# Attention in groups: the reciprocals of the softmax sums enter through the turn of the probabilities

**Trace summary.** The page is one execution under the profiler, slowest core; times in us unless marked ns, Lnnn a source line. Parts: engine busy times, 40 slices in busy tenths (PEclk is TensorE's granted clock), DMA queues, the critical chain, the costliest instruction groups (busy, mean ns, idle before and its releaser), DMA issues.

```text
span 2156.4 us, 41572 instructions
## 1 busy us (share of the span) xinstructions
PE 1963.2 (91%) x16842; PEld 1730.8 (80%) x16842; DVE 1187.9 (55%) x1809; ACT 1018.4 (47%) x1592; POOL 157.8 (7%) x151
## 2 busy tenths in 40 slices
PE   5998899888999999989888879999789998898997
PEld 4783588786778787868788779999779998778997
DVE  4421578644542343355356557656557655677654
ACT  5332467523441242253533346545656655357653
POOL 0000100001000000100234310000011001011000
PEclk9999899868999999999999999999999999899999
DMA  8330268431233333332200055665444655415653
GB/s 268 90 122 29 77 207 250 151 98 49 78 98 88 89 97 90 88 98 79 60 4 4 13 145 162 176 186 148 121 115 144 187 172 149 128 39 153 189 171 113
DMA packets 441803, 254.60 MB, mean 118 GB/s; under 512 B 10816, under 2 KB 440512, under 8 KB 441536
## 3 DMA queue, kind: packets, MB, share of 16 engines
q1 hardware_dynamic: 441664, 252.59, 40.3%
HBM read 251.51 MB, written 1.05 MB: 117 GB/s over the span
## 4 chain that ended last, share of the span: by engine, by line
PE 83%; DVE 10%; ACT 3%; issue 2%; DMA 1%; POOL 0%; DVEq 0%; ACTq 0%; SPq 0%; POOLq 0%
PE bank L380 20%; PE bank L382 20%; PE bank L381 20%; PE bank L372 4%; PE bank L590 2%; DVE weights_lo L330 2%; PE bank L591 2%; PE bank L1946 2%; ACT weights_hi L323 1%; PE bank L928 1%; PE bank L1155 1%; PE bank L1963 1%; PE bank L598 1%; DVE h L2566 1%; PE bank L1960 1%
## 5 line engine op out<-in xcount | busy, mean ns | idle before, releaser
L330 DVE TENSOR_TENSOR weights_lo<-ring,weights_hi 128x1024 fp32r<-128x1024 f32 x472 | 579.2, 1230 | 375.5 <-ACT weights_hi L323 370.6
L380 PE MATMUL bank<-x_hi,weights_hi 128*128 128x256 f32 (+1 forms) x2024 | 648.5, 320 | 71.3 <-DVE x_lo L523 19.5
L323 ACT ACTIVATE weights_hi<-ring 128x1024 fp32r<-128x1024 f32 x472 | 496.1, 1055 | 404.1 <-PE bank L382 378.6
L381 PE MATMUL bank<-x_lo,weights_hi 128*128 128x256 f32 (+1 forms) x2024 | 639.8, 316 | 0.0
L382 PE MATMUL bank<-x_hi,weights_lo 128*128 128x256 f32 (+1 forms) x2024 | 639.4, 316 | 0.0
L380 PEld LDWEIGHTS bank<-x_hi,weights_hi 128*128 128x128 f32 x2024 | 391.5, 193 | 106.8 <-issue 75.1
L381 PEld LDWEIGHTS bank<-x_lo,weights_hi 128*128 128x128 f32 x2024 | 391.6, 193 | 24.8 <-issue 1.4
L382 PEld LDWEIGHTS bank<-x_hi,weights_lo 128*128 128x128 f32 x2024 | 391.4, 193 | 23.1
L380 PE MATMUL bank<-hidden_hi,weights_hi 128*128 128x256 f32 (+1 forms) x864 | 273.0, 316 | 10.0 <-DVE hidden_lo L1490 6.8
L382 PE MATMUL bank<-hidden_hi,weights_lo 128*128 128x256 f32 (+1 forms) x864 | 272.3, 315 | 0.0
L381 PE MATMUL bank<-hidden_lo,weights_hi 128*128 128x256 f32 (+1 forms) x864 | 271.3, 314 | 0.0
(11 more groups left out here) (370 smaller groups left out, 2387.4 us busy)
## 6 DMA issues: line engine op xcount, KB each, us to landing
ring<-mlp_w SPq DMA_DIRECT2D x128, 512.0 KB, 4.0
ring<-ada_w SPq DMA_DIRECT2D x96, 512.0 KB, 4.7
ring<-w_ffn_in SPq DMA_DIRECT2D x88, 512.0 KB, 3.9
ring<-w_ffn_out SPq DMA_DIRECT2D x32, 512.0 KB, 3.9
ring<-gdn_w_in SPq DMA_DIRECT2D x24, 512.0 KB, 3.9
ring<-even_w_in SPq DMA_DIRECT2D x18, 512.0 KB, 4.3
ring<-w_out SPq DMA_DIRECT2D x16, 512.0 KB, 4.0
ring<-w_in_a SPq DMA_DIRECT2D x14, 512.0 KB, 3.8
```

The source lines that it names most:

```text
L323: nc.scalar.activation(w_hi[:, g % AHEAD, :], ring[:, g % RAW, :], ACT.Copy).then_inc(hi_done[g % AHEAD].sem, 1)
L330: nc.vector.tensor_tensor(w_lo[:, g % AHEAD, :], ring[:, g % RAW, :], w_hi[:, g % AHEAD, :].bitcast(F32), ALU.subtract).then_inc(lo_done[g ...
L380: pe.matmul(dst, lhs[0](k), rhs[0](k), start=start and k == 0, stop=False)
L381: pe.matmul(dst, lhs[0](k), rhs[1](k), start=False, stop=False)
```

**Starting point.**

| what | value |
|---|---|
| runs shown | 2153.6, 2156.18 and 2158.66 us; median 2156.18 us |
| the profiled execution | 2158.21 us, of which the span from first to last instruction is 2156.4 us |
| mean granted TensorE clock | 0.949 of full speed |
| busy share of PE / PEld / DVE / ACT / POOL | 91% / 80% / 55% / 47% / 7% |
| chain of work that ended last | PE 83%, DVE 10%, ACT 3%, issue 2%, DMA 1% |

**Task.**

```python
def memory_attention(q, mk, mv):
    bsz, seq = q.shape[0], q.shape[1]
    s = jnp.einsum("bshd,bmhd->bhsm", q, mk).astype(jnp.float32) * (HEAD_DIM ** -0.5)
    p = jax.nn.softmax(s, axis=-1).astype(mv.dtype)
    o = jnp.einsum("bhsm,bmhd->bshd", p, mv)
    return o.reshape(bsz, seq, MEM_WIDTH)

# sliding_window_attention_with_sinks, from its masked scores on:
    m = jnp.maximum(jnp.max(scores, axis=-1, keepdims=True), sink)
    e = jnp.exp(scores - m)
    probs = e / (jnp.sum(e, axis=-1, keepdims=True) + jnp.exp(sink - m))
    out = jnp.einsum("bnkgqc,bnckd->bnqkgd", probs.astype(v.dtype), vb)
```

**Patch.** The multiplication of the probabilities by the reciprocals (L2742) goes. DVE only makes the reciprocals and signals them on a new semaphore, `att_roots`. POOL makes for each head of the group a 128x128 diagonal matrix of the reciprocals, as one product of `ident` (repeated over the heads) with the reciprocals (repeated along the columns), in a part of the tile `a` that three groups use in turn, and signals `att_probs`. PE turns and scales in one: in place of the transpose stands a plain product of the probabilities, as stationary operand, with the head's diagonal. The exponentials stay unscaled in their room. DVE's wait for `att_probs` of group i-3 goes. POOL's loop now covers every group of both stages, so its list begins with the wait on `small` and with `mem_att_a`, ahead of the norms.

```diff
-        att_sinks = sig("att_sinks")
+        att_sinks, att_roots = sig("att_sinks"), sig("att_roots")
+                self.roots = att_roots.take(self.n)
+            def diagonal(self, i, x):
+                return a[:, i % 3, x * P:(x + 1) * P]
 # pe
-                                ins = pe.transpose(to[:, at:at + P], self.probs(j)[:, x, b * P:(b + 1) * P], ident)
+                                ins = pe.matmul(to[:, at:at + P], self.probs(j)[:, x, b * P:(b + 1) * P], self.diagonal(j, x), start=True, stop=True)
 # dve
-                        self.wait(dve, att_probs, i - 3)
-                        link(dve, nc.vector.reciprocal(self.small(j, 3), self.small(j, 2)))
-                        r = self.small(j, 3).rearrange("p (h o) -> p h o", o=1).broadcast_to((P, len(g["heads"]), g["nk"]))
-                        nc.vector.tensor_tensor(self.probs(j), self.probs(j), r, ALU.mult).then_inc(att_probs.sem, 1)
+                        nc.vector.reciprocal(self.small(j, 3), self.small(j, 2)).then_inc(att_roots.sem, 1)
             def pool(self, pool):
-                for i in self.sunk:
-                    self.wait(pool, att_turned, i - 3)
-                    nc.gpsimd.tensor_copy(self.wide(i)[:, :, self.groups[i]["nk"]], self.groups[i]["sinks"])\
-                        .then_inc(att_sinks.sem, 1)
+                for i in range(self.n + 1):
+                    if i in self.sunk:
+                        self.wait(pool, att_turned, i - 3)
+                        nc.gpsimd.tensor_copy(self.wide(i)[:, :, self.groups[i]["nk"]], self.groups[i]["sinks"])\
+                            .then_inc(att_sinks.sem, 1)
+                    j = i - 1
+                    if j >= 0:
+                        pool.wait_ge(att_roots.sem, self.roots + j + 1)
+                        self.wait(pool, att_turned, j - 3)
+                        n = len(self.groups[j]["heads"])
+                        r = self.small(j, 3).rearrange("p (h o) -> p h o", o=1).broadcast_to((P, n, P))
+                        to = a[:, j % 3, 0:n * P].rearrange("p (h k) -> p h k", h=n)
+                        each = ident.rearrange("p (o k) -> p o k", o=1).broadcast_to((P, n, P))
+                        nc.gpsimd.tensor_tensor(to, each, r, ALU.mult).then_inc(att_probs.sem, 1)
         def pool_second(pool):
+            pool.wait_ge(B["small"].sem, 4)
+            mem_att_a.pool(pool)
             for x in (post_a, ffn_a.pre, ffn_a.post, pre_kv):
                 x.norm.pool_add(pool)
-            pool.wait_ge(B["small"].sem, 4)
             att_b.pool(pool)
```

**Outcome.** New time over old: 1.0032, so close to no change.

The changed kernel takes 2163.37 us (median of 22 runs, 2158.66 to 2170.87), the kernel before 2157.41 us in the same comparison (22 runs, 2149.63 to 2164.2). The ratio is 1.0032, with a 95% interval of 1.0021 to 1.0043: 0.2% to 0.4% slower. Slower was forecast with the highest chance, by 5.2 us and to 2161.4 us; the medians differ by 6.0 us.

A forecast was written before the change was run, and what follows sets the result against it. TensorE bounds the kernel as a whole, VectorE by a hair att_b's steady part. Terms 1.7 + 4.4 = 6.1 us, less 0.9 for the clock, give +5.2 and 2161.4 us; range 2156 to 2166.

The forecast's parts named there:

- The bound before and its slack: att_b's steady part: VectorE sets 2.80 us a group, TensorE needs 2.66, so the slack is 0.14 us.
- Two rows a product: Turn on TensorE: four tiles go from 4 rows to 8, adding 0.46 us at full clock, 0.85 at half.
- Diagonals hidden: GpSimd in the steady part: a two-head diagonal takes 0.62 us and is ready with 0.6 us to spare.
- att_b: +4.4 us at an unchanged clock, up to 1.7 back: att_b: longer turns and late last diagonals add 4.4 us; an earlier clock rise gives back at most 1.7.
- the bound of 3.4 us: att_b: the clock rises at most some 3.4 us earlier, worth -1.7 us; the other bound is no change.
- mem_att_a: +1.7 us: mem_att_a: half-speed and later turns move the next projection from 1591.09 to 1592.8, 1.7 us more.
- credited 0.9 us: Clock term: the middle between no change and -1.7 us, taken as -0.9 us.
- summed 6.1: Both stages at an unchanged clock: 1.7 us in mem_att_a plus 4.4 us in att_b.
- The rise at once: Rival, both stages: new turns bring the full clock as soon as they begin, 8.5 us back, 2153.8 us; chance 0.14.
- VectorE's relief is real: Rival: a diagonal product is one row, TensorE stays at 2.66 us a group, -1 us, 2155.2 us; chance 0.05.
- GpSimd was no bound: Judges the rival that diagonals take 1.5 us and become the bound, +4 us beyond the forecast, 2165.4 us; chance 0.10.
- Four rows: Rival: each product takes four rows, 16 us more at full clock, 2177 us; chance 0.03.

The follow-up runs named there:

- relief_only: Changed kernel with its turn again a transpose with the identity, diagonals made but unused, so scaling left out; ratio 1.0011 against the kernel before.
- diag_twice: Changed kernel with GpSimd making each diagonal twice, one after the other; 2163.78 us in one run.
- turn_product: Kernel before with its turn a plain product with the identity in place of a transpose, VectorE still scaling; ratio 1.0035 against the kernel before.
- transpose_twice: Kernel before with each transpose made twice into the same place; ratio 1.0027 against the kernel before.
- diag_four: Changed kernel with GpSimd making each diagonal four times; 2191 us in one run.
- turn_rounded: Changed kernel with exponentials and diagonals written in the rounded 32-bit type, the turn one row a tile; ratio 1.0114 against the kernel before.

**Why the prediction was right.**

- *The bound before and its slack.* Right. VectorE set 2.80 us a group, TensorE needed 2.66: relief_only gave 2.66.
- *Two rows a product.* Right: 136 rows. The step was put at 0.115 us, so 0.46 us a turn of four; the turn grew from 0.59 to 1.09, by 0.50. So the price was a little low, and the group came to 3.16 instead of 3.12. At half clock the new turn takes 2.01 us (1579.30 to 1581.31) and not the 1.89 of the values product. The weight loads differ in the same sense, 192 ns for the turn's 128x128 operand and 137 ns for the values' 128x64 in the median; that they are the reason was not tested.
- *Diagonals hidden.* Right: 0.61 us (taken 0.62), 0.83 us for three heads (taken 0.83), 0.68 us to spare (taken 0.6). diag_twice, with 0.6 us more, puts the edge where the sum had it. The diagonals cost 0.3 us at att_b's end, as taken (against turn_product).
- *att_b: +4.4 us at an unchanged clock, up to 1.7 back.* It was +3.46, with 3.3 us less of half clock behind the first turn (7.9 for 11.2 us), worth 1.65; the bound of 3.4 us, for which the prediction shows no row, was reached. So the rows cost 5.1 us: 0.7 more than summed, of which the step in the steady part and the half-clock turns explain about half. The remainder isn't assigned.
- *mem_att_a: +1.7 us.* Here a term of the sum was missing: it was +3.65. The rise of the clock was held at its place, with a credit only for an earlier one. It came 3.3 us later after the first turn (9.2 for 5.9 us), which costs 1.64 us. The rows account for the remaining 2.0, the forecast's 1.7 with the dearer steps. The prediction's bounds allowed only an earlier rise.
- *The whole, and luck in it.* Behind the first turns the two stages had 17.1 us of low clock before, and 17.1 after. So the clock gave nothing back in all, where the prediction had credited 0.9 us, and the rows cost 7.1 us where it had summed 6.1. That is 5.2 against the stages' 7.1. That the errors stayed so small is in part luck: the clock moved by 1.65 us in one stage and by 1.64 in the other, in opposite senses, and only one of the two senses had been considered. The forecast of 2161.4 us is 2.0 below the 2163.37 measured; 1.2 of that is the median of the kernel before, 2157.41 in the comparison for 2156.18.
- *The rivals.* The rise at once didn't come, and in transpose_twice transposes did for the clock what products did. VectorE's relief is real only by 1.0 to 1.3 us and was not had, since the product took two rows. GpSimd was no bound. Four rows were not there.

Left open is why the eight-row turns end the low stretch of att_b 3.4 us sooner and that of mem_att_a 3.4 us later. It was so in both of the changed kernel's traces, in turn_product, transpose_twice and diag_twice, and in none of the three traces of the kernel before. But two traces show that the number of rows isn't all of it. relief_only had the late rise in mem_att_a once with four rows, where the clock had fallen earlier than elsewhere. And diag_four had 13.7 us in att_b with eight rows; there the first turn came 6.1 us after the fall, for 1.5 to 3.4 us in the others.

**What to carry to other kernels.**

Before relieving the busiest engine of a pipelined stage, add up what the next engine needs for a turn of the loop from starts that follow without a wait: the difference, here 0.14 us of the 0.69 removed, is all that the relief can bring. Work that "rides along for free" on a matmul isn't free if it turns a transpose (one row) into a 32-bit product (two rows): look for the number of rows a product leaves in the trace. And where a stage runs partly at half clock, let the term for the clock have both signs.

**What the runs showed of the hardware.**

- TensorE's clock can stay low under work without a pause. In turn_rounded it stayed at 1.2 GHz to the end of att_b, while the profile shows TensorE busy without a pause from the first turn to the last product (60.39 us of the stage's 67.83); with four transposes, eight transpose rows or eight product rows in the place of the four rounded rows, it rose within 14 us of its fall. The rounded rows are as many and as large as the four transposes (128x128, four in 1.05 us at half clock), so their kind went with the difference. There is one trace of it; the mean clock of the kernel's five runs was 0.931 to 0.933, for 0.942 to 0.949 in the runs of the kernel before beside them. Why is open.
- More rows moved the rise in both directions, 3.4 us earlier after the fall in one stage and 3.4 us later in the other.
- A turn of eight transpose rows took 1.02 us from its start to that of the values (1887.51 to 1888.53 in transpose_twice), one of eight product rows 1.09. The weight loads of transposes are the shorter ones, 142 ns for 128x128 (L2707 before) against 192 (L2712).
- GpSimd's product with both inputs repeated along an axis took 0.61 us for 128x256, steadily (612 ns minimum and median), and 0.85 us for a 128x256 in place with one input dense in `arena` and one repeated.
